# Memory keys and values in three fp32r products, with the sums of squares and the rotary key's fold ahead of the keys

## The chip, the cores and the metric

The kernel runs on one NeuronCore of one Trainium2 chip. The metric is the device time of one execution in microseconds (us). TensorE (PE in the profile) multiplies matrices, VectorE (DVE), ScalarE (ACT) and GpSimd (POOL) work elementwise, SyncE (SP) issues most DMA transfers. All engines run at the same time and wait for each other by semaphores.

## The reference, cut to what matters

One layer of an encoder for 512 prompt frames and 64 sample frames (576 columns in all), in fp32: an input projection, three branches (convolution, latent attention, attention on a memory), gates, an output projection, then a mixture of 32 experts. The part that the change touches:

```python
proj = x @ w_in                       # GLU | q latent | kv latent + rotary key | memory queries | gates
q    = rms_norm(q_down, g_qa) @ w_uq
c_kv = rms_norm(kv_down[..., :KV_LORA], g_kva)          # KV_LORA = 256
k_rot = apply_rope(kv_down[..., KV_LORA:], cos, sin)    # 32 columns
mem_k = (mem_prompt @ w_mem_k).reshape(n, 256, 4, 128)  # prompt only: 256 memory tokens, 1024 wide
mem_v = (mem_prompt @ w_mem_v).reshape(n, 256, 4, 128)
s = einsum('nthd,nmhd->nhtm', mem_q, mem_k) * 128**-0.5 # 4 heads
y_mem = einsum('nhtm,nmhd->nthd', softmax(s), mem_v)
```

`mem_k` and `mem_v` are outputs as well.

## The kernel before, in words

Everything is held transposed: features lie on the 128 partitions, frames in columns. Weights come in slots of 1024 columns through a ring of three buffers (`raw_ring`, list `ITEMS`); SyncE loads the next slot as soon as the slot three places earlier is given up (`released`). TensorE works through a list written out by hand (`JOBS`); each job has one of four pairs of PSUM banks in turn, and begins when the job four places earlier has been read out.

An fp32 product of 128 x 128 by n columns goes through TensorE as two records. The input projections avoid that with split parts. ScalarE copies a weight slot to fp32r (`high_parts`, L1214, `w_hi`), a second engine subtracts that copy from the slot (`low_part`, L512, `w_lo`), and TensorE makes three fp32r products, high by high, high by low and low by high, summed in PSUM (`product`, L757). `x` is split the same way (`x_hi`, `x_lo`). The high and low parts have two buffers each, used in turn. Which engine subtracts is fixed: VectorE for the slots named in `CONV_STEPS` and the `g0` gates, GpSimd for the others (`low_parts`). The low parts of all split slots are made in the order of the list, each after the one before it.

In front of the memory's attention the jobs are, in order: the GLU columns, `q0` to `q2`, `kv0`, `kv1`, the memory queries `mq0` to `mq3` (all split), then `kr` (the rotary key, plain fp32 from the unsplit `x`, four partial sums, L801), `mk0` (L740 through `gemm`), `kr_sum` (the fold of the four partial sums, L818), `mk1`, `q_ss` and `kv_ss` (sums of squares through a product with ones, L770), `mk2`, `mk3`, then the values `mv_0` to `mv_3` (L836), which accumulate in two PSUM banks; the first four score products of the memory's attention (`scores`, L781) go ahead of `mv_3`. Keys and values of the memory are plain fp32: 8 products of 256 columns for each key job, 4 of 512 for each slot of values.

VectorE in the same stretch makes the low parts of the projections' slots and, between them, the depthwise convolution: 31 taps for each of four channel groups, each a multiply-and-add of the padded GLU columns into the running sum (`taps`, L1522). The order is fixed: 7 taps after each low part, three adds for the sums of squares and 7 taps after the one of `mq3`, then `taps(19)`, then the norms of the latents (reciprocal L1560 and L1566, products L1563 and L1568), the rotary key (to L1580), and then the memory's attention: for each of 20 units (tile and head) a row maximum (L1589) and the normalisation (L1596, L1597), with a tap between every second pair of units.

For a unit of the attention TensorE makes the scores (L781), ScalarE the exponentials (L1282), VectorE divides by the sum, TensorE transposes the weights (L852), ScalarE moves them back (L1270) and TensorE multiplies them with the values (L872). Scores run four units ahead. ScalarE takes the exponentials of units 0 to 2 and then moves the two banks of values to SBUF (L1304) before the transposes begin.

GpSimd's program in this stretch: constants, then the DMA issues of the convolution's state, of the latents (L2054, after VectorE's norms), of the rotary key and of the memory's keys and values, and much later the splits of the branches' outputs (L2067, L2069). In the gates' stage it subtracts for most slots (L512) and adds branches (L2087, L2091).

Behind the memory's attention come the up-projections, the latent attention, the gates with the branches' output products, the output projection, the router and the experts, whose weights SyncE loads from the gates' end on.

## Time and profile before

| what | us |
|---|---|
| three timed runs | 857.51, 859.07, 860.60 (median 859.07) |
| the profiled execution's own time | 858.51 |
| its span, first to last instruction | 855.6 |
| TensorE busy | 793.8 (93%) |
| VectorE busy | 375.0 (44%) |
| ScalarE busy | 239.4 (28%) |
| GpSimd busy | 160.7 (19%) |
| mean granted TensorE clock | 0.972 |
| chain that ended last, by engine | PE 73%, DMA 18%, DVE 4%, issue 2%, SPq 2%, ACT 1% |

The busy shares are means over stages of very different kinds, so they don't say what bounds one of them. The chain of waits does: it is followed back from the last instruction, at each step to what released it. The timelines list an engine's instructions with their start, how long they took, and in square brackets the idle time in front with the engine that ended it.

### The profile page before, as it was taken

The numbers are of one execution on the slowest core, as the hardware profiler recorded it, in microseconds if no ns is written. First come the engines' busy times: TensorE is split into PE (matmuls) and PEld (weight loads), VectorE is DVE, ScalarE is ACT, GpSimd is POOL, SyncE is SP. The second block draws the span as 40 slices with busy tenths as digits, with TensorE's granted clock in tenths as the row PEclk, the third lists the DMA queues.
The fourth block names the chain that finished last, engine by engine and source line by source line (L and its number), as shares of the span: only waits on it lengthen the run. The fifth ranks groups of instructions, "written<-read, shape, count | busy, mean of one in ns | idle before, by whom it ended". The sixth has DMA issues, their size and how long they took to land.

```text
span 855.6 us, 12244 instructions
## 1 busy us (share of the span) xinstructions
PE 793.8 (93%) x4884; PEld 581.7 (68%) x4884; DVE 375.0 (44%) x676; ACT 239.4 (28%) x463; POOL 160.7 (19%) x160
## 2 busy tenths in 40 slices
PE   5999999999899999999999999998899989786894
PEld 5999986775465999999999994776333333222242
DVE  4799997866676421011101115657321111111227
ACT  5123312744677622122212232011111000000132
POOL 5000001000411343444344330002101011011020
PEclk9999999999999999999999999999899989998798
DMA  8433224213100463222221209659899999999993
GB/s 320 138 103 97 65 75 148 87 47 62 49 2 1 154 207 97 87 67 82 99 87 62 87 1 386 238 208 402 324 388 422 422 424 424 421 425 423 422 386 124
DMA packets 33427, 172.44 MB, mean 202 GB/s; under 512 B 6350, under 2 KB 6910, under 8 KB 25048
## 3 DMA queue, kind: packets, MB, share of 16 engines
q1 hardware_dynamic: 28888, 161.30, 49.6%
q0 software_dynamic: 4480, 10.34, 3.2%
q8 instruction: 39, 0.64, 0.3%
q14 instruction: 20, 0.16, 0.1%
HBM read 162.07 MB, written 15.20 MB: 207 GB/s over the span
## 4 chain that ended last, share of the span: by engine, by line
PE 73%; DMA 18%; DVE 4%; issue 2%; SPq 2%; ACT 1%; POOL 0%; POOLq 0%; ACTq 0%; DVEq 0%
PE PS L757 40%; DMA expert<-in_w_e 7%; PE PS L960 7%; DMA x_rows<-rows,tabs 6%; PE PS L1093 6%; PE PS L740 5%; PE PS L872 3%; PE PS L785 2%; DMA lnbc<-in_b_ln 2%; PE PS L852 2%; PE PS L836 2%; PE PS L916 1%; SPq L689 1%; DMA rows<-x_rows,tabs 1%; PE PS L1117 1%
## 5 line engine op out<-in xcount | busy, mean ns | idle before, releaser
L757 PE MATMUL PS<-x_hi,w_hi 128*128 128x288 f32 (+2 forms) x656 | 142.0, 298 | 9.9 <-DVE x_lo L1505 9.0
L757 PE MATMUL PS<-x_lo,w_hi 128*128 128x288 f32 (+2 forms) x656 | 141.5, 298 | 0.0
L757 PE MATMUL PS<-x_hi,w_lo 128*128 128x288 f32 (+2 forms) x656 | 141.3, 297 | 0.0
L1093 PE MATMUL PS<-expert,moe_tmp 128*64 128x512 f32 (+2 forms) x576 | 113.1, 635 | 12.8 <-DMA expert<-in_w_e 11.3
L1214 ACT ACTIVATE w_hi<-raw_ring 128x1024 fp32r<-128x1024 f32 (+1 forms) x57 | 57.1, 1001 | 214.4 <-PE PS L757 208.5
L757 PEld LDWEIGHTS PS<-x_hi,w_hi 128*128 128x128 f32 x656 | 106.2, 191 | 10.2 <-POOL w_lo L512 9.0
L757 PEld LDWEIGHTS PS<-x_lo,w_hi 128*128 128x128 f32 x656 | 106.3, 191 | 0.0
L757 PEld LDWEIGHTS PS<-x_hi,w_lo 128*128 128x128 f32 x656 | 106.3, 191 | 0.0
L512 POOL TENSOR_TENSOR w_lo<-raw_ring,w_hi 128x1024 fp32r<-128x1024 f32 (+1 forms) x33 | 70.1, 2124 | 136.2 <-ACT w_hi L1214 136.2
L1522 DVE SCALAR_TENSOR_TENSOR conv_z<-attn_tmp,wdw,conv_z 128x576 f32<-128x576 f32 x120 | 90.6, 814 | 0.3
L1093 PEld LDWEIGHTS PS<-expert,moe_tmp 128*64 128x64 f32 (+2 forms) x576 | 35.9, 135 | 78.3 <-issue 76.4
L1660 DVE TENSOR_TENSOR attn_tmp<-attn_tmp,PS 128x576 f32<-128x576 f32 x24 | 18.1, 754 | 148.7 <-PE PS L757 148.7
L1117 PE MATMUL PS<-expert,moe_tmp 128*32 128x512 f32 (+2 forms) x272 | 56.0, 656 | 3.6 <-DMA expert<-in_w_e 3.6
L1869 DVE TENSOR_TENSOR moe_tmp<-moe_tmp,PS 128x256 f32<-128x256 f32 x15 | 6.3, 422 | 106.7 <-ACT moe_tmp L1414 106.7
L512 DVE TENSOR_TENSOR w_lo<-raw_ring,w_hi 128x1024 fp32r<-128x1024 f32 x24 | 30.4, 1268 | 48.3 <-ACT w_hi L1214 47.9
L1117 PEld LDWEIGHTS PS<-expert,moe_tmp 128*32 128x32 f32 (+2 forms) x272 | 16.2, 138 | 33.6 <-issue 33.6
L1414 ACT ACTIVATE moe_tmp<-PS 128x256 f32<-128x256 f32 x15 | 5.8, 384 | 117.2 <-PE PS L1093 117.2
L1589 DVE TENSOR_REDUCE nb<-PS 128x1 f32<-128x256 f32 (+5 forms) x60 | 27.8, 464 | 20.5 <-PE PS L785 13.3
L2102 POOL DMA_INDIRECT rows<-x_rows,tabs x12 | 12.1, 1009 | 128.6 <-DMA x_rows<-rows,tabs 112.7
L1890 DVE SCALAR_TENSOR_TENSOR rows<-PS,w_slot,rows 128x1024 f32<-128x1024 f32 x12 | 15.4, 1284 | 43.3 <-PE PS L1117 43.3
L1043 PE MATMUL PS<-ident,rows 128*128 128x128 f32 x120 | 18.0, 298 | 15.6 <-DMA rows<-x_rows,tabs 12.1
L1043 PEld LDWEIGHTS PS<-ident,rows 128*128 128x128 f32 x120 | 14.2, 150 | 27.0 <-DMA rows<-x_rows,tabs 17.2
(343 smaller groups left out, 1178.2 us busy)
## 6 DMA issues: line engine op xcount, KB each, us to landing
expert<-in_w_e SPq DMA_DIRECT2D x30, 2048.0 KB, 25.2
expert<-in_w_e SPq DMA_DIRECT2D x34, 1024.0 KB, 25.1
raw_ring<-in_w_gate_t SPq DMA_DIRECT2D x24, 512.0 KB, 3.5
raw_ring<-in_w_glu_t SPq DMA_DIRECT2D x8, 512.0 KB, 4.7
raw_ring<-in_w_como_t SPq DMA_DIRECT2D x8, 512.0 KB, 3.6
heads<-in_w_out SPq DMA_DIRECT2D x1, 4096.0 KB, 13.8
x_rows<-x_tiles SPq DMA_DIRECT2D x8, 512.0 KB, 5.4
expert_out<-x_rows SPq DMA_DIRECT2D x8, 512.0 KB, 16.0
```

Source lines behind the costliest of these rows:

```text
L512: eng.tensor_tensor(WL[:, n % 2, 0:size], ring[:, i % RING, 0:size], WH[:, n % 2, 0:size].bitcast(F32), ALU.subtract).then_inc(w_lo, 1)
L740: mm = pe.matmul(half(name, s, m, n), w[:, k, :], rhs(k, s), start=(k == 0), stop=(k == nk - 1))
L757: mm = pe.matmul(half(name, s, 128, cols[s]), w[:, n % 2, at + 128 * k:at + 128 * k + 128], x[:, k, t0[s]:t0[s] + cols[s]], start=(k == 0 ...
L872: mm = pe.matmul(PS[r * w:(r + 1) * w, 4 + g % 2, 128 * c:128 * c + nr], v, PT[kind][0:nk, n % 4, 128 * j:128 * j + nr], start=(j == 0), s ...
L960: mm = pe.matmul(PS[r0:r0 + nr, 2 * (PAIR[f"c{tt}"]) + s, :], m, w[:, 512 * s:512 * s + 512], start=(k == 0 and n == 0), stop=(k == KT - 1 ...
L1043: mm = pe.transpose(PS[:, k // 4, 128 * (k % 4):128 * (k % 4) + CAP], xg[b][0:CAP, 128 * k:128 * k + 128], ident[0:CAP, 0:CAP])
L1093: mm = pe.matmul(PS[r0:r0 + nr, 2, :].rearrange("p (s f) -> p s f", s=2), xgT[:, k, r0:r0 + nr], w13[s % NB][:, :, k, :], start=(k == 0), ...
L1117: mm = pe.matmul(banks[r0:r0 + nr, h, :], turned[:, j, r0:r0 + nr], w2[s % NB][:, j, 512 * h:512 * h + 512], start=(j == 0), stop=(j == 1))
L1214: act.activation(WH[:, n % 2, 0:size], ring[:, i % RING, 0:size], ACT.Copy).then_inc(w_hi, 1)
L1522: ins = dve.scalar_tensor_tensor(dst, src, wdw[:, c, j:j + 1], dst, ALU.mult, ALU.add)
L1589: dve.tensor_reduce(nb[0:nr, n % 8:n % 8 + 1], PS[0:nr, S_BANK[n % 4], 0:nk], AX.X, ALU.max, negate=True).then_inc(max_done, 1)
L1660: dve.tensor_tensor(split(gate[:, j % 2, n, :]), split(gate[:, j % 2, n, :]), both(f"{name}_{j}"), ALU.mult).then_inc(gate_mul, 1)
```

## The change

- The memory's weight slots `mk0` to `mk3` and `mv_0` to `mv_3` join the split slots: ScalarE copies the high part of each, GpSimd subtracts the low part, TensorE makes three fp32r products for each product of before. The memory itself is split once: `MEM_HI` by ScalarE into part of the space of the unsplit `x`, `MEM_LO` by GpSimd in place.
- The high and low parts get a third buffer for these slots (`WH2`, `WL2`, also in the unsplit `x`'s space), and a table says which buffer a slot uses (`W_BUF`) and which slot must be used up before (`W_PREV`, `parts_read`). A ring slot of the memory is now given up when its low part is made.
- `kr` goes ahead of the memory queries in the jobs and in the loads, since its product reads the unsplit `x`.
- `kr_sum`, `q_ss` and `kv_ss` go ahead of `mk0`; on ScalarE their read-outs, with the loads of the square root's and the exponential's tables, go ahead of the keys' read-outs.
- GpSimd's nine subtractions stand between the issues of the convolution's state and of the latents.
- VectorE's program is unchanged.

```diff
--- before.py
+++ after.py
@@ -62,8 +62,8 @@
 JOBS = []
 for _c in range(4):
     JOBS += [f"glu_b{_c}", f"glu_a{_c}"]
-JOBS += ["q0", "q1", "q2", "kv0", "kv1", "mq0", "mq1", "mq2", "mq3", "kr",
-         "mk0", "kr_sum", "mk1", "q_ss", "kv_ss", "mk2", "mk3", "mv0", "mv1"]
+JOBS += ["q0", "q1", "q2", "kv0", "kv1", "kr", "mq0", "mq1", "mq2", "mq3",
+         "kr_sum", "q_ss", "kv_ss", "mk0", "mk1", "mk2", "mk3", "mv0", "mv1"]
 JOBS += [f"un{i}" for i in range(4)] + ["ur0", "ur1", "conv_mean"] + [f"uk{i}" for i in range(4)] + [f"uv{i}" for i in range(7)] + ["conv_var"]
 for _j in range(8):
     JOBS += [f"{_n}_{_j}" for _n in (("g0", "g1", "yc", "ym", "g2", "yx") if _j else ("g0", "g1", "g2", "yc", "ym", "yx"))]
@@ -84,7 +84,7 @@
 ITEMS = []
 for _c in range(4):
     ITEMS += [(f"glu_b{_c}", 1024, f"glu_b{_c}"), (f"glu_a{_c}", 1024, f"glu_a{_c}")]
-ITEMS += [(n, 1024, n) for n in ("q0", "q1", "q2", "kv0", "kv1", "mq0", "mq1", "mq2", "mq3")] + [("kr", 256, "kr")]
+ITEMS += [(n, 256 if n == "kr" else 1024, n) for n in ("q0", "q1", "q2", "kv0", "kv1", "kr", "mq0", "mq1", "mq2", "mq3")]
 ITEMS += [(f"mk{i}", 1024, f"mk{i}") for i in range(4)] + [(f"mv_{i}", 1024, "mv1") for i in range(4)]
 ITEMS += [("uq0", 768, "un1"), ("uq1", 768, "un3"), ("uq2", 768, "ur1"), ("uk", 1024, "uk3"), ("uv", 1024, "uv6")]
 for _j in range(8):
@@ -93,8 +93,12 @@
 ITEM = {n: i for i, (n, _, _) in enumerate(ITEMS)}
 
 
-SPLIT = [n for n, _, _ in ITEMS if n != "kr" and n[0] != "u" and n[:2] not in ("mk", "mv")]
+SPLIT = [n for n, _, _ in ITEMS if n != "kr" and n[0] != "u"]
 SP_AT = {n: i for i, n in enumerate(SPLIT)}
+W_BUF = {SP_AT["mk0"] + i: 2 - i % 3 for i in range(8)}
+W_BUF = {n: W_BUF.get(n, n % 2) for n in range(len(SPLIT))}
+W_PREV = {n: max((p for p in range(n) if W_BUF[p] == W_BUF[n]), default=None) for n in W_BUF}
+assert all(W_BUF[n] == n % 2 for n in W_BUF if n > SP_AT["mv_3"])
 
 
 
@@ -233,6 +237,10 @@
         omT = region("mla_out", BR + 2304, 2304).rearrange("p (c t) -> p c t", c=4)
         oxT = region("mem_out_T", BR + 4608, 2304).rearrange("p (c t) -> p c t", c=4)
 
+        WH2 = nc.alloc_sbuf_tensor_at("w_hi_2", [128, SLOT], F32R, offset=base + 4 * (BR + 4352))
+        WL2 = nc.alloc_sbuf_tensor_at("w_lo_2", [128, SLOT], F32R, offset=base + 4 * (BR + 5376))
+        MEM_HI = nc.alloc_sbuf_tensor_at("mem_hi", [128, KT, MT], F32R, offset=base + 4 * (BR + 2304))
+        MEM_LO = nc.alloc_sbuf_tensor_at("mem_lo", [128, KT, MT], F32R, offset=base + 4 * (QGo + 1152))
         branch = {"z": zT, "om": omT, "ox": oxT}
         BH = {n: nc.alloc_sbuf_tensor_at(f"{n}_hi", [128, 4, T], F32R, offset=base + 4 * (WFo + 2304 * i)) for i, n in enumerate(branch)}
         BL = {n: nc.alloc_sbuf_tensor_at(f"{n}_lo", [128, 4, T], F32R, offset=base + 4 * (BR + 2304 * i)) for i, n in enumerate(branch)}
@@ -482,9 +490,18 @@
 
             if name in SP_AT:
                 return (w_lo, SP_AT[name] + 1)
+            return (job_done, JOB[ITEMS[ITEM[name]][2]] + 1)
+
+        def parts_read(name):
             if name[:3] == "mv_" and name != "mv_3":
                 return (mv_used, int(name[3:]) + 1)
             return (job_done, JOB[ITEMS[ITEM[name]][2]] + 1)
+
+        def w_high(n):
+            return WH2[:, :] if W_BUF[n] == 2 else WH[:, W_BUF[n], :]
+
+        def w_low(n):
+            return WL2[:, :] if W_BUF[n] == 2 else WL[:, W_BUF[n], :]
 
         def w_item(name):
             return ring[:, ITEM[name] % RING, :]
@@ -509,7 +526,7 @@
             eng.wait_ge(w_hi, n + 1)
             if n >= 1:
                 eng.wait_ge(w_lo, n)
-            eng.tensor_tensor(WL[:, n % 2, 0:size], ring[:, i % RING, 0:size], WH[:, n % 2, 0:size].bitcast(F32),
+            eng.tensor_tensor(w_low(n)[:, 0:size], ring[:, i % RING, 0:size], w_high(n)[:, 0:size].bitcast(F32),
                               ALU.subtract).then_inc(w_lo, 1)
 
         block = ctx.enter_context(nc.Block())
@@ -752,11 +769,11 @@
                 for k in range(nk):
                     if first:
                         pe.wait_ge(x_lo, k + 1)
-                    for w, x in ((WH, xh), (WH, xl), (WL, xh)):
+                    for i, (w, x) in enumerate(((w_high(n), xh), (w_high(n), xl), (w_low(n), xh))):
                         for s in range(2):
-                            mm = pe.matmul(half(name, s, 128, cols[s]), w[:, n % 2, at + 128 * k:at + 128 * k + 128],
+                            mm = pe.matmul(half(name, s, 128, cols[s]), w[:, at + 128 * k:at + 128 * k + 128],
                                            x[:, k, t0[s]:t0[s] + cols[s]],
-                                           start=(k == 0 and w is WH and x is xh), stop=(k == nk - 1 and w is WL))
+                                           start=(k == 0 and i == 0), stop=(k == nk - 1 and i == 2))
                 mm.then_inc(job_done, 1)
 
             def proj(name, first=False, cols=(HT, HT)):
@@ -790,7 +807,7 @@
             for c in range(4):
                 proj(f"glu_b{c}", first=(c == 0))
                 proj(f"glu_a{c}", cols=GLU_A)
-            for name in ("q0", "q1", "q2", "kv0", "kv1", "mq0", "mq1", "mq2", "mq3"):
+            for name in ("q0", "q1", "q2", "kv0", "kv1"):
                 proj(name)
             w = item("kr")[:, 0:KT * ROPE].rearrange("p (k m) -> p k m", k=KT)
             begin("kr")
@@ -801,26 +818,28 @@
                         mm = pe.matmul(PS[ROPE * q:ROPE * q + ROPE, 2 * (PAIR["kr"]) + s, 0:HT], w[:, k, :],
                                        x_raw[:, k, HT * s:HT * s + HT], start=(kk == 0), stop=(kk == 1))
             mm.then_inc(job_done, 1)
+            for name in ("mq0", "mq1", "mq2", "mq3"):
+                proj(name)
             pe.wait_ge(const_ready, 4)
-            pe.wait_ge(in_mem, 48)
-
-            def mem_key(h):
-                w = item(f"mk{h}").rearrange("p (k m) -> p k m", k=KT)
-                gemm(f"mk{h}", w, lambda k, s: memT[:, k, :], KT, n=MT, halves=1)
+            begin("kr_sum")
+            pe.wait_ge(fold_ready, 1)
+            pe.wait_ge(kr_read, 1)
+            for s in range(2):
+                mm = pe.matmul(half("kr_sum", s, ROPE), fold[:, :], rp[:, 2, HT * s:HT * s + HT], start=True, stop=True)
+            mm.then_inc(job_done, 1)
+            pe.wait_ge(lat_sum, 2)
+            total("q_ss", 1, sq)
+            total("kv_ss", 1, rp)
 
             for h in range(MH):
-                mem_key(h)
-                if h == 0:
-                    begin("kr_sum")
-                    pe.wait_ge(fold_ready, 1)
-                    pe.wait_ge(kr_read, 1)
-                    for s in range(2):
-                        mm = pe.matmul(half("kr_sum", s, ROPE), fold[:, :], rp[:, 2, HT * s:HT * s + HT], start=True, stop=True)
-                    mm.then_inc(job_done, 1)
-                if h == 1:
-                    pe.wait_ge(lat_sum, 2)
-                    total("q_ss", 1, sq)
-                    total("kv_ss", 1, rp)
+                n = SP_AT[f"mk{h}"]
+                begin(f"mk{h}")
+                pe.wait_ge(w_lo, n + 1)
+                for k in range(KT):
+                    for i, (w, x) in enumerate(((w_high(n), MEM_HI), (w_high(n), MEM_LO), (w_low(n), MEM_HI))):
+                        mm = pe.matmul(half(f"mk{h}", 0, 128, MT), w[:, 128 * k:128 * k + 128], x[:, k, :],
+                                       start=(k == 0 and i == 0), stop=(k == KT - 1 and i == 2))
+                mm.then_inc(job_done, 1)
             begin("mv0")
             begin("mv1")
             for i in range(4):
@@ -829,12 +848,14 @@
                     pe.wait_ge(mem_proj, 8)
                     for n in range(LEAD):
                         scores(n)
-                w = item(f"mv_{i}").rearrange("p (k n) -> p k n", k=2)
+                v = SP_AT[f"mv_{i}"]
+                pe.wait_ge(w_lo, v + 1)
                 for kk in range(2):
                     k = 2 * i + kk
                     for m in range(2):
-                        mm = pe.matmul(half(f"mv{m}", 0, 128, 512), memT[:, k, 128 * m:128 * m + 128], w[:, kk, :],
-                                       start=(k == 0), stop=(k == KT - 1))
+                        for r, (x, w) in enumerate(((MEM_HI, w_high(v)), (MEM_HI, w_low(v)), (MEM_LO, w_high(v)))):
+                            mm = pe.matmul(half(f"mv{m}", 0, 128, 512), x[:, k, 128 * m:128 * m + 128], w[:, 512 * kk:512 * kk + 512],
+                                           start=(k == 0 and r == 0), stop=(k == KT - 1 and r == 2))
                         if k == KT - 1:
                             mm.then_inc(job_done, 1)
                 if i < 3:
@@ -1208,10 +1229,10 @@
                     n = parts[0]
                     i = ITEM[SPLIT[n]]
                     act.wait_ge(ring_full[i % RING], 16 * (i // RING + 1))
-                    if n >= 2:
-                        wait_job(act, ITEMS[ITEM[SPLIT[n - 2]]][2])
+                    if W_PREV[n] is not None:
+                        act.wait_ge(*parts_read(SPLIT[W_PREV[n]]))
                     size = ITEMS[i][1]
-                    act.activation(WH[:, n % 2, 0:size], ring[:, i % RING, 0:size], ACT.Copy).then_inc(w_hi, 1)
+                    act.activation(w_high(n)[:, 0:size], ring[:, i % RING, 0:size], ACT.Copy).then_inc(w_hi, 1)
                     parts[0] += 1
 
             high_parts("glu_b0")
@@ -1236,27 +1257,29 @@
                 act.activation(split(kvd[:, i, :]), both(f"kv{i}"), ACT.Copy).then_inc(lat_raw, 1)
                 act.wait_ge(lat_raw, i + 4)
                 act.activation(rp[:, i, :], kvd[:, i, :], ACT.Square).then_inc(lat_sq, 1)
-            for h in range(MH):
-                if h < 2:
-                    high_parts(f"mq{h + 2}")
-                wait_job(act, f"mq{h}")
-                act.activation(split(memq[:, h, :]), both(f"mq{h}"), ACT.Copy, scale=MD ** -0.5).then_inc(mem_proj, 1)
             act.wait_ge(const_ready, 4)
             wait_job(act, "kr")
             act.activation(split(rp[:, 2, :]), both("kr"), ACT.Copy).then_inc(kr_read, 1)
-
+            act.wait_ge(in_mem, 48)
+            link(act.activation(MEM_HI[:, :, :], memT, ACT.Copy))
+            for h in range(MH):
+                high_parts(("mq2", "mq3", "mk0", "mk1")[h])
+                wait_job(act, f"mq{h}")
+                act.activation(split(memq[:, h, :]), both(f"mq{h}"), ACT.Copy, scale=MD ** -0.5).then_inc(mem_proj, 1)
+
+            high_parts("mk2")
+            wait_job(act, "kr_sum")
+            act.activation(split(rp[0:32, 2, :]), both("kr_sum", 32), ACT.Copy).then_inc(kr_read, 1)
+            wait_job(act, "q_ss")
+            act.activation(split(norms[:, 0, :]), both("q_ss"), ACT.Sqrt, bias=eps[:, :], scale=1.0 / QL).then_inc(lat_std, 1)
+            wait_job(act, "kv_ss")
+            act.activation(split(norms[:, 1, :]), both("kv_ss"), ACT.Sqrt, bias=eps[:, :], scale=1.0 / KVL).then_inc(lat_std, 1)
+            act.activation(warm[:, :], eps[:, :], ACT.Exp)
             for h in range(MH):
                 wait_job(act, f"mk{h}")
                 act.activation(mkT[:, 0, h, :], half(f"mk{h}", 0, 128, MT), ACT.Copy).then_inc(mem_proj, 1)
-                if h == 0:
-                    wait_job(act, "kr_sum")
-                    act.activation(split(rp[0:32, 2, :]), both("kr_sum", 32), ACT.Copy).then_inc(kr_read, 1)
-                if h == 1:
-                    wait_job(act, "q_ss")
-                    act.activation(split(norms[:, 0, :]), both("q_ss"), ACT.Sqrt, bias=eps[:, :], scale=1.0 / QL).then_inc(lat_std, 1)
-                    wait_job(act, "kv_ss")
-                    act.activation(split(norms[:, 1, :]), both("kv_ss"), ACT.Sqrt, bias=eps[:, :], scale=1.0 / KVL).then_inc(lat_std, 1)
-                    act.activation(warm[:, :], eps[:, :], ACT.Exp)
+                high_parts(("mk3", "mv_0", "mv_1", "mv_2")[h])
+            high_parts("mv_3")
             def evac_probs(n):
                 kind, i, h = UNITS[n]
                 nr = TILES[i][1]
@@ -2050,6 +2073,9 @@
             pool.wait_ge(u_ready, 4)
             pool.dma_start(o["conv_prompt_T"], U[:, :, PSEG - 1, SEG:SEG + PAD]).then_inc(conv_out, 16)
             pool.dma_start(o["conv_sample_T"], U[:, :, PSEG, SEG:SEG + PAD]).then_inc(conv_out, 16)
+            pool.wait_ge(w_hi, SP_AT["mq2"] + 1)
+            link(pool.tensor_tensor(MEM_LO[:, :, :], memT, MEM_HI[:, :, :].bitcast(F32), ALU.subtract))
+            low_parts("mv_3")
             pool.wait_ge(ck_ready, 2)
             pool.dma_start(o["latent_T"][:, :, 0:TP], ck[:, :, 0:TP]).then_inc(lat_out, 16)
             pool.dma_start(o["latent_T"][:, :, TP:T], ck[:, :, TP + PAST:KEYS]).then_inc(lat_out, 16)
```

## Rows read from the trace of the kernel before

**Rows 1.** Chain that ended last, in order of time: start us, us, what.
```profile
99.99 19.34 PE PS L757 x145
119.32 2.08 PE PS L801 x32
121.40 3.65 PE PS L740 x16
...
131.73 6.91 PE PS L740 x32
138.63 10.30 PE PS L836 x24
...
150.66 3.45 PE PS L836 x8
...
154.78 0.44 PE PS L852 x2
```

**Rows 2.** Timeline of VectorE, 85 to 150 us: start us, us, instruction, [idle before].
```profile
111.00 19.04 DVE L1522 SCALAR_TENSOR_TENSOR conv_z<-attn_tmp,wdw,conv_z 128x576 f32<-128x576 f32 x26
132.30 3.75 DVE L1560 RECIPROCAL heads<-heads 128x576 f32<-128x576 f32 x1 [2.25 <-ACT heads L1256]
...
146.66 0.21 DVE L1580 TENSOR_TENSOR proj_tmp<-proj_tmp 32x64 f32<-32x64 f32 x1
149.41 0.86 DVE L1589 TENSOR_REDUCE nb<-PS 128x1 f32<-128x256 f32 x2 [2.54 <-PE PS L781]
```

**Rows 3.** Timeline of VectorE, 153 to 157 us.
```profile
153.24 0.81 DVE L1522 SCALAR_TENSOR_TENSOR conv_z<-attn_tmp,wdw,conv_z 128x576 f32<-128x576 f32 x1
155.69 0.42 DVE L1589 TENSOR_REDUCE nb<-PS 128x1 f32<-128x256 f32 x1 [1.64 <-PE PS L781]
```

**Rows 4.** Timeline of GpSimd, 100 to 235 us, its first row.
```profile
144.16 0.67 POOL L2054 DMA_DIRECT2D out_latent_T<-proj_tmp  x1 [77.11 <-DVE proj_tmp L1569]
```

**Rows 5.** Timeline of TensorE in the output projection, 533 to 540 us.
```profile
533.28 0.62 PE L960 MATMUL PS<-w_out_hi,merged_hi 128*128 128x512 f32 x2
533.74 0.62 PE L960 MATMUL PS<-w_out_hi,merged_lo 128*128 128x512 f32 x2
```

**Rows 6.** Costliest groups: xcount | busy us, mean ns | idle before, releaser.
```profile
L1214 ACT ACTIVATE w_hi<-raw_ring 128x1024 fp32r<-128x1024 f32 (+1 forms) x57 | 57.1, 1001 | 214.4 <-PE PS L757 208.5
```

**Rows 7.** Groups of GpSimd, shapes kept apart, same columns.
```profile
L512 POOL TENSOR_TENSOR w_lo<-raw_ring,w_hi 128x1024 fp32r<-128x1024 f32 x25 | 59.7, 2389 | 108.0 <-ACT w_hi L1214 108.0
...
L512 POOL TENSOR_TENSOR w_lo<-raw_ring,w_hi 128x512 fp32r<-128x512 f32 x8 | 10.4, 1296 | 28.2 <-ACT w_hi L1214 28.2
```

**Rows 8.** Timelines of GpSimd and VectorE, 279 to 294 us.
```profile
279.80 2.37 POOL L512 TENSOR_TENSOR w_lo<-raw_ring,w_hi 128x1024 fp32r<-128x1024 f32 x1
280.69 3.75 DVE L1647 RECIPROCAL proj_tmp<-proj_tmp 128x576 f32<-128x576 f32 x1 [4.64 <-ACT proj_tmp L1347]
...
287.79 2.42 POOL L512 TENSOR_TENSOR w_lo<-raw_ring,w_hi 128x1024 fp32r<-128x1024 f32 x1 [5.62 <-ACT w_hi L1214]
289.22 1.60 DVE L1652 TENSOR_TENSOR z_lo<-conv_z,z_hi 128x576 fp32r<-128x576 f32 x1 [1.98 <-ACT z_hi L1357]
...
293.65 0.76 DVE L1652 TENSOR_TENSOR z_lo<-conv_z,z_hi 128x576 fp32r<-128x576 f32 x1 [0.72 <-ACT z_hi L1357]
```

**Rows 9.** Timeline of all engines, 305 to 310 us.
```profile
306.62 1.42 POOL L2087 TENSOR_TENSOR attn_tmp<-attn_tmp 128x576 f32<-128x576 f32 x1 [5.17 <-DVE attn_tmp L1660]
...
306.95 2.18 DVE L512 TENSOR_TENSOR w_lo<-raw_ring,w_hi 128x1024 fp32r<-128x1024 f32 x1 [0.41 <-ACT w_hi L1214]
```

**Rows 10.** Timeline of VectorE and GpSimd, 224 to 229 us.
```profile
224.51 1.22 DVE L512 TENSOR_TENSOR w_lo<-raw_ring,w_hi 128x1024 fp32r<-128x1024 f32 x1
...
225.17 1.08 POOL L2067 CAST ox_hi<-mem_out_T 128x576 fp32r<-128x576 f32 x1 [69.06 <-ACT heads L1331]
...
227.70 0.67 POOL L2067 CAST ox_hi<-mem_out_T 128x576 fp32r<-128x576 f32 x1
```

**Rows 11.** Busy time by stretch: PE, PEld, DVE, ACT, POOL busy (instructions), PEclk, DMA.
```profile
278.00:282.00 4.00, 3.49 (x20) 3.38 (x17) 1.31 (x1) 3.75 (x5) 3.29 (x3) 0.57 0.00 0
```

## The prediction

> **What bounds the kernel now.** I read the chain of waits first, in order of time. From 100 us to the attention on the memory it is TensorE without a gap: the projections [rows 1], one product each 0.1334 us (19.34 us for 145); then `kr` for 2.08 us; keys of the memory (16 records in 3.65 us, 32 in 6.91); values (24 records in 10.30 us, 0.43 us a record, so 32 take 13.7). Whoever reads only this sees a stage bound by TensorE and expects the saved products back as time.
>
> The second view is VectorE's timeline of that stretch. It is the engine next in line, and almost as full: behind the low part of `mq3` and three adds come 26 convolution taps in one run (19.04 us from 111.00), the first reciprocal at 132.30 after a wait of only 2.25 us, and then work without a hole to 146.87 (146.66 + 0.21) [rows 2]. After another 2.54 us of waiting it takes the first row maximum at 149.41. TensorE resumes after the values at 154.78 [rows 1], VectorE takes the fifth row maximum at 155.69 after waiting 1.64 us, though its last tap was over at 154.05 [rows 3]. So VectorE's slack against TensorE in this stage is these three waits, 2.25 + 2.54 + 1.64 = 6.4 us.
>
> The third view is GpSimd's: idle for 77.11 us before 144.16 [rows 4]. That is the hole into which the change puts its subtractions, and it lies exactly on VectorE's taps.
>
> **The change part by part.**
>
> *Products.* Keys: 2 x 3.65 + 6.91 = 14.2 us become 4 x 24 fp32r products of 256 columns. The trace has 288 columns at 0.1334 us; scaled by columns 0.119. 96 products cost 11.4 to 12.8 us. Values: 13.7 us become 48 products of 512 columns; a pair of that width starts 0.46 us after the pair before it [rows 5], so 0.23 each, 11.0 us. TensorE saves 4.1 to 5.5 us, and the end of the values, with nothing late, moves from 154.1 to about 149 to 150.
>
> *`kr` ahead of the memory queries, fold and sums of squares ahead of the keys.* The same TensorE work in another order. It does make VectorE wait: the low part of `mq2` needs its high part, which needs `mq0` done, and `mq0` now comes 2.08 us later. So VectorE loses 2.1 us there; the sums of squares end some 3 us after `mq3` (from 121.40 to 131.73 there lie two keys of 3.65 and 3.0 us of fold and sums), near 124.4 instead of 131.7, so the 2.25 us wait in front of the first reciprocal goes. Net on VectorE: nothing.
>
> *ScalarE.* Eight more slot copies of 1.0 us and one of twice the width, about 2.0 us [rows 6]: 10 us on an engine that waits for TensorE's jobs here. It stays ahead of the use by two or three us per slot; if that cover went, each late slot would delay TensorE by that much, but TensorE waits for VectorE later anyway (below).
>
> *SyncE's queue.* `mq2`'s load now waits for `kr`'s products, with all of job `mq0` (48 x 0.1334 = 6.4 us) to land in; the memory's slots come free at their low parts, sooner than before. I cost it at nothing.
>
> *GpSimd.* It gets nine subtractions: eight of 1024 columns at 2.39 us and the memory's own of 2048. 512 columns take 1.30 and 1024 take 2.39 [rows 7], 2.13 ns a column, so 2048 take 4.58. Sum 8 x 2.39 + 4.58 = 23.7 us. By GpSimd's own pace that is fine: 2.4 us a slot against about 3 us of products. All nine lie between the high part of `mq2` and `mv_3`'s use on TensorE, about 147 by the times above.
>
> The question is what they do to VectorE. Three places in the trace show both engines together. A VectorE subtraction with both inputs in SBUF, issued at 289.22 while GpSimd subtracted from 287.79 to 290.21, took 1.60 us where its like takes 0.76 [rows 8]: it started 0.15 us before GpSimd's end. The low part at 306.95, beside a GpSimd add that ended at 308.04, took 2.18 us [rows 9] and not 1.22 [rows 10]: it started 0.13 before that end. A reciprocal, with one SBUF input, took 3.75 us beside GpSimd's subtraction of 279.80 [rows 8] and 3.75 alone [rows 2]: not touched. The other way round, a GpSimd cast issued at 225.17 during a VectorE subtraction that ended at 225.73 took 1.08 us and not 0.67 [rows 10]. So whoever starts first keeps the other out for the whole instruction. The taps read two tensors from SBUF (the padded GLU columns and the running sum); no row shows a tap beside a subtraction, add or cast of GpSimd. Bounds for one GpSimd subtraction: VectorE loses nothing (as the reciprocal) or its whole length but 0.15 us (as the two subtractions). I take the second, since a tap is like those in its inputs, and keep the first for a rival.
>
> The Trainium skill, page "SBUF — State Buffer", section "Who interferes with whom", states it generally: a VectorE instruction with two SBUF inputs contends with a GpSimd instruction that reads SBUF, and the second to issue is blocked for the whole of the first. The rows above agree for subtractions; by the page the taps too would be shut out, and no run here shows it yet.
>
> *The sum.* VectorE loses 23.7 - 9 x 0.15 = 22.35 us, all of it in contended work (the low parts, the adds and the taps: with 22 us more these last from 130.0 to about 152, past GpSimd's last subtraction). With +2.1 and -2.25 from the reordering, its norms end not at 146.87 but at 169.1, and the first row maximum follows at once, 19.7 us late. From there to readiness for the fifth it takes 154.05 - 149.41 = 4.64 us: 173.7 against 155.69, **+18.1 us**. TensorE finishes the values near 150 and idles some 20 us. After less than that (the sparse end of the second attention) its granted clock was 0.57 over 278 to 282 [rows 11], which is 3.4 of the 4 us at the lower of its two levels. I estimate half of as much lost at the restart, 1.7 us, bounds 0 and 3.4. Behind this stage everything hangs on this start: the second attention, the gates and the expert loads, which wait for the gates' end, move by the same amount. 18.1 + 1.7 = 19.8 on the profiled execution's own 858.51 us: **878 us**. That execution lies 0.6 us under the median of 859.07, inside the spread of 857.51 to 860.60.
>
> The memory's subtraction and VectorE's low part of `mq2` wait for the same high part. Whichever comes first, a low part of `mq2` or `mq3` is ready under 1 us late for TensorE (4.58 + 1.22 after a copy of 1.0 against 6.4). It is covered by the idle 20 us behind; without that it would cost its 0.7 us.
>
> **Rivals.**
>
> *Faster: the taps are not shut out.* For it: no row shows a tap blocked, and the reciprocal was not. Against: both contended subtractions. Then VectorE's norms still end at 146.9, the fifth row maximum is due at 151.5 instead of 155.69 (-4.2), TensorE ends 4.1 to 5.5 earlier, and ScalarE takes three exponentials ahead of the two evacuations of the values, which gives back about 1: **855 us**. It decides from the point where the nine subtractions cost VectorE under 4.2 of their 22.35 us, a fifth.
>
> *GpSimd starves.* If VectorE's run of taps keeps GpSimd out instead, the memory's subtraction still gets in while VectorE waits for `mq2`, but the low part of `mk0` comes only behind the taps, at 130.0 + 2.1 + 4.4 + 2.4 = 139. TensorE would be ready for it at 121.40 + 3.0 (fold and sums ahead), so it is 14.6 late and saves 4.8 by its cheaper products: +10, **868 us**. For it: the taps issue back to back. Against: the cast of 225.17 waited only for the one instruction in progress.
>
> *The products are not cheaper.* Fp32r at 0.23 for 512 columns speaks against it, and it would not show: TensorE is 20 us off the path by the forecast.
>
> **How the numbers follow.** Forecast 0.79, own range 872 to 885 (loss per subtraction between 2.0 and 2.4 us, clock between 0 and 3.4); starved GpSimd 0.07; faster 0.10; a small loss of lock time that lands near the old time 0.04. Slower 0.88, same 0.02, faster 0.10; 0.3% (2.6 us) is about what a measurement tells here. The range for 8 in 10: 864 to 885, which takes in the starved case and leaves the faster one out.
>
> **What would show it.** Right: taps between the low part of `mq2` and about 147 us that last up to 3 us instead of 0.81 [rows 3], GpSimd's subtractions of 2.4 to 3.1 us between them, the first reciprocal near 154 (132.30 + 22), the first row maximum near 169, TensorE idle between the values (near 150) and the first transposes (near 171) with VectorE named as releaser. Wrong: taps of 0.81 us beside GpSimd's subtractions, a first row maximum at 147, and a time near 855; or taps undisturbed and TensorE waiting for GpSimd's low part of `mk0`, near 868.

## The result, and the profile after

The changed kernel takes 880.12 us (median; 877.45 to 882.54 over four runs) against 858.68 (857.51 to 860.6): ratio 1.0234, 95% interval 1.0209 to 1.026. Its profiled execution took 877.45 us, 18.9 more than that of before. (One run of e6 below, of 900.72 us, fell into a slower state and is left out of its ratio.) The page of the changed kernel: the span, TensorE's busy row, and the engines' shares of the chain that ended last.

```profile
span 875.7 us, 12373 instructions
...
PE 788.8 (90%) x4932; PEld 586.0 (67%) x4932; DVE 395.9 (45%) x676; ACT 248.5 (28%) x472; POOL 189.3 (22%) x169
...
PE 65%; DMA 17%; DVE 11%; issue 2%; SPq 2%; ACT 1%; POOL 0%; POOLq 0%; ACTq 0%; DVEq 0%
```

TensorE is busy 5.0 us less than before, and the span is 20.1 us longer. VectorE's part of the chain went from 4% to 11%, though it gained no instruction. Its timeline in the changed kernel (start us, us, instruction, how many, [idle before]; L1545 is a tap, L1583 the norms' reciprocal, L1612 a row maximum):

```profile
103.84 1.23 DVE L529 TENSOR_TENSOR w_lo<-raw_ring,w_hi 128x1024 fp32r<-128x1024 f32 x1 [2.35 <-ACT w_hi L1235]
104.99 9.54 DVE L1545 SCALAR_TENSOR_TENSOR conv_z<-attn_tmp,wdw,conv_z 128x576 f32<-128x576 f32 x7
...
117.03 2.83 DVE L1579 TENSOR_TENSOR heads<-heads 128x576 f32<-128x576 f32 x1
...
119.79 34.05 DVE L1545 SCALAR_TENSOR_TENSOR conv_z<-attn_tmp,wdw,conv_z 128x576 f32<-128x576 f32 x26
153.76 3.75 DVE L1583 RECIPROCAL heads<-heads 128x576 f32<-128x576 f32 x1
168.11 0.21 DVE L1603 TENSOR_TENSOR proj_tmp<-proj_tmp 32x64 f32<-32x64 f32 x1
168.24 0.74 DVE L1612 TENSOR_REDUCE nb<-PS 128x1 f32<-128x256 f32 x2
...
174.10 0.42 DVE L1612 TENSOR_REDUCE nb<-PS 128x1 f32<-128x256 f32 x1 [1.23 <-PE PS L798]
```

The same 26 taps that took 19.04 us [rows 2] take 34.05. The wait ahead of the reciprocal is gone, and still it starts 21.5 us later; the fifth row maximum moves from 155.69 [rows 3] to 174.10. Two shorter victims lie ahead: seven taps that took 5.19 us take 9.54, and an add of 0.76 takes 2.83. Their rows in the kernel before:

```profile
102.46 5.19 DVE L1522 SCALAR_TENSOR_TENSOR conv_z<-attn_tmp,wdw,conv_z 128x576 f32<-128x576 f32 x7
...
110.32 0.76 DVE L1556 TENSOR_TENSOR heads<-heads 128x576 f32<-128x576 f32 x1
```

The durations of those 26 taps (ns, least, median, greatest):

```profile
L1545 DVE SCALAR_TENSOR_TENSOR conv_z<-attn_tmp,wdw,conv_z x26: 804/809/2959, 119.8 to 153.0; 128x576 f32<-128x576 f32 x26
```

The median tap is what it was. The lost time sits in a few taps, the longest of them 2.15 us over the median; 15.01 us are seven times that. In the same stretch GpSimd makes seven subtractions of 1024 columns (the second of the pair at 115.84, one at 124.13, five from 130.07); its first of that pair meets the add, and the memory's own meets the seven taps. e1 and e2 below test whether this is the cause.

```profile
103.90 5.63 POOL L2077 TENSOR_TENSOR mem_lo<-heads,mem_hi 128x2048 fp32r<-128x2048 f32 x1 [36.59 <-ACT w_hi L1235]
115.84 6.28 POOL L529 TENSOR_TENSOR w_lo<-raw_ring,w_hi 128x1024 fp32r<-128x1024 f32 x2 [6.30 <-DVE w_lo L529]
124.13 3.03 POOL L529 TENSOR_TENSOR w_lo<-raw_ring,w_hi 128x1024 fp32r<-128x1024 f32 x1 [2.02 <-ACT w_hi L1235]
...
130.07 14.39 POOL L529 TENSOR_TENSOR w_lo<-raw_ring,w_hi 128x1024 fp32r<-128x1024 f32 x5 [2.92 <-ACT w_hi L1235]
```

TensorE in the changed kernel (L840 keys, L857 values, L873 the attention's first transposes, L757 the first job behind the attention). Starts of neighbouring products lie 0.12 us apart in the keys and 0.23 in the values; they end near 149.8, where rows 1 have 154.1, and then TensorE has nothing for 22.7 us.

```profile
125.84 0.28 PE L840 MATMUL PS<-mem_hi,w_hi 128*128 128x256 f32 x1
125.96 0.28 PE L840 MATMUL PS<-mem_lo,w_hi 128*128 128x256 f32 x1
...
148.28 0.39 PE L857 MATMUL PS<-w_hi,mem_hi 128*128 128x512 f32 x1
148.51 0.39 PE L857 MATMUL PS<-w_lo,mem_hi 128*128 128x512 f32 x1
...
149.42 0.39 PE L857 MATMUL PS<-w_hi,mem_lo 128*128 128x512 f32 x1
172.52 0.69 PE L873 MATMUL PS<-ident,heads 128*128 128x128 f32 x2 [22.71 <-ACT heads L1327]
...
197.48 17.73 PE L757 MATMUL PS<-proj_tmp,raw_ring 128*128 128x288 f32 x72 [0.47 <-ACT mem_out_T L1320]
```

The releaser named is ScalarE's move of the values, but that one stands in ScalarE's queue behind exponentials that wait for VectorE's first row maximum: the last releaser is not the cause. The answering row of before for the job behind the attention, from TensorE's timeline:

```profile
178.12 17.73 PE L740 MATMUL PS<-proj_tmp,raw_ring 128*128 128x288 f32 x72 [0.47 <-ACT mem_out_T L1297]
```

So the attention starts 17.7 us late (172.52 against 154.78) and ends 19.4 late. Between the two lies the clock. Busy time by stretch in the changed kernel (us, PE busy, granted clock, DMA share, GB/s):

```profile
150.00:160.00 10.00, 0.00 (x0) 0.62 0.00 0
160.00:170.00 10.00, 0.00 (x0) 0.50 0.20 66
170.00:175.00 5.00, 2.48 (x10) 0.50 0.24 93
175.00:180.00 5.00, 5.00 (x34) 0.88 0.30 119
180.00:185.00 5.00, 5.00 (x37) 1.00 0.00 0
```

### The profile page after: what moved, and what is told of

Its sections match the earlier page's. It is cut to its first block, busy times and chain, and to the rows that moved or that the text cites. A ratio compares the mean times of both kernels' runs of the same rounds, so it can differ in the third digit from the quotient of the medians.

```text
span 875.7 us, 12373 instructions
## 1 busy us (share of the span) xinstructions
PE 788.8 (90%) x4932; PEld 586.0 (67%) x4932; DVE 395.9 (45%) x676; ACT 248.5 (28%) x472; POOL 189.3 (22%) x169
## 4 chain that ended last, share of the span: by engine, by line
PE 65%; DMA 17%; DVE 11%; issue 2%; SPq 2%; ACT 1%; POOL 0%; POOLq 0%; ACTq 0%; DVEq 0%
PE PS L774 37%; DMA expert<-in_w_e 7%; PE PS L981 6%; DMA x_rows<-rows,tabs 6%; PE PS L1114 5%; DVE conv_z L1545 5%; PE PS L757 3%; PE PS L893 3%; DMA lnbc<-in_b_ln 2%; PE PS L802 2%; PE PS L873 2%; SPq L706 1%; PE PS L937 1%; PE PS L1138 1%; DMA rows<-x_rows,tabs 1%
## 5 line engine op out<-in xcount | busy, mean ns | idle before, releaser
L1235 ACT ACTIVATE w_hi<-raw_ring 128x1024 fp32r<-128x1024 f32 (+1 forms) x65 | 65.4, 1007 | 215.8 <-PE PS L774 207.6
L529 POOL TENSOR_TENSOR w_lo<-raw_ring,w_hi 128x1024 fp32r<-128x1024 f32 (+1 forms) x41 | 93.1, 2271 | 148.2 <-ACT w_hi L1235 141.2
L1114 PE MATMUL PS<-expert,moe_tmp 128*64 128x512 f32 (+2 forms) x576 | 109.4, 612 | 12.6 <-DMA expert<-in_w_e 11.1
L1545 DVE SCALAR_TENSOR_TENSOR conv_z<-attn_tmp,wdw,conv_z 128x576 f32<-128x576 f32 x120 | 109.9, 973 | 0.3
L1683 DVE TENSOR_TENSOR attn_tmp<-attn_tmp,PS 128x576 f32<-128x576 f32 x24 | 18.1, 753 | 148.8 <-PE PS L774 148.8
L1612 DVE TENSOR_REDUCE nb<-PS 128x1 f32<-128x256 f32 (+5 forms) x60 | 27.7, 463 | 20.3 <-PE PS L802 15.0
```

Source lines behind the costliest of these rows:

```text
L529: eng.tensor_tensor(w_low(n)[:, 0:size], ring[:, i % RING, 0:size], w_high(n)[:, 0:size].bitcast(F32), ALU.subtract).then_inc(w_lo, 1)
L1114: mm = pe.matmul(PS[r0:r0 + nr, 2, :].rearrange("p (s f) -> p s f", s=2), xgT[:, k, r0:r0 + nr], w13[s % NB][:, :, k, :], start=(k == 0), ...
L1235: act.activation(w_high(n)[:, 0:size], ring[:, i % RING, 0:size], ACT.Copy).then_inc(w_hi, 1)
L1545: ins = dve.scalar_tensor_tensor(dst, src, wdw[:, c, j:j + 1], dst, ALU.mult, ALU.add)
L1612: dve.tensor_reduce(nb[0:nr, n % 8:n % 8 + 1], PS[0:nr, S_BANK[n % 4], 0:nk], AX.X, ALU.max, negate=True).then_inc(max_done, 1)
L1683: dve.tensor_tensor(split(gate[:, j % 2, n, :]), split(gate[:, j % 2, n, :]), both(f"{name}_{j}"), ALU.mult).then_inc(gate_mul, 1)
```

## The experiments

All ten runs, read at the same places (start us of VectorE's first row maximum, of TensorE's first transposes of the attention, of the job behind it):

| kernel | row max | transposes | behind | median us | ratio (95%) |
|---|---|---|---|---|---|
| before | 149.41 | 154.78 | 178.12 | 858.68 | |
| changed | 168.24 | 172.52 | 197.48 | 880.12 | 1.0234 (1.0209 to 1.026) |
| e1_read_load | 166.84 | 171.12 | 196.37 | 877.87 | 1.0198 (1.016 to 1.0235) |
| e2_write_load | 150.02 | 155.39 | 178.73 | 858.56 | 0.9979 (0.996 to 0.9999) |
| e3_low_by_act | 146.60 | 150.88 | 175.77 | 859.27 | 0.9992 (0.9972 to 1.0012) |
| e4_low_by_dve | 158.70 | 162.98 | 187.92 | 870.82 | 1.012 (1.0084 to 1.0155) |
| e5_order_only | 150.10 | 155.48 | 178.82 | 860.23 | 0.9994 (0.9974 to 1.0014) |
| e6_act_low_fewer_taps | 145.12 | 149.80 | 173.14 | 857.67 | 0.9959 (0.9943 to 0.9976) |
| e7_act_dve_balanced | 146.63 | 151.31 | 174.65 | 868.91 | 1.0091 (1.0072 to 1.0109) |
| e8_warm_gap | 167.98 | 192.06 | 215.35 | 896.81 | 1.042 (1.039 to 1.0449) |
| e9_balanced_queue | 146.00 | 150.68 | 174.02 | 857.91 | 0.9972 (0.9955 to 0.9989) |
| e10_warm_gap_46 | 169.06 | 173.34 | 196.69 | 877.69 | 1.0192 (1.0169 to 1.0215) |

Ratios of e1 to e10 are to runs of the kernel before beside them (medians 859.93 to 860.49).

**e1, e2: is it GpSimd's reading?** Theory: GpSimd's subtractions keep VectorE's taps out. Rival: the reordering or the new products delay VectorE, or any work on GpSimd would. So the kernel before gets nothing of the change but a load on GpSimd, at the changed kernel's places: ten subtractions of the split input into a free region, or 25 memsets.

```diff
+            for at, count in (("hi", 2), ("lo", 2), ("mq3", 1), ("mk0", 5)):      # memsets: 5, 5, 2, 13
+                ...
+                for _ in range(count):
+                    link(pool.tensor_tensor(DUMMY, XH[:, 0:2, 0:512].bitcast(F32), XL[:, 0:2, 0:512].bitcast(F32), ALU.subtract))
+                    # e2 in its place: link(pool.memset(DUMMY, 0.0))
```

e1: 

> The kernel before, with GpSimd work added that nothing uses: ten subtractions of 1024 columns of x_hi and x_lo into a free region, at the moments at which the changed kernel makes its nine; the products are those of before. Theory (GpSimd operations that read SBUF shut the taps out for their whole length): VectorE loses 10 x 2.24 = 22.4 us, first row maximum at 146.9 + 22.4 - 2.25 = 167, fifth at 171.7 against 155.69, +16.0, and 1.6 us at the lower clock: 876 us. Rival (the taps are not shut out, the changed kernel is slow through its split products or their order): 859 us, taps of 0.74 us a piece.

e2: 

> The kernel before with 25 memsets of 1024 columns on GpSimd (0.95 us each, 23.7 us) at the same moments, writing into the same region and reading nothing from SBUF. Theory (only operations of GpSimd that read SBUF shut out an instruction with two SBUF inputs): 859 us, 26 taps in 19.0 us. Rival (any work of GpSimd in SBUF shuts the taps out): 876 us as with the subtractions.

VectorE with the subtractions beside it, then with the memsets:

```profile
118.67 33.77 DVE L1524 SCALAR_TENSOR_TENSOR conv_z<-attn_tmp,wdw,conv_z 128x576 f32<-128x576 f32 x26
152.36 3.74 DVE L1562 RECIPROCAL heads<-heads 128x576 f32<-128x576 f32 x1
```

```profile
111.60 19.04 DVE L1524 SCALAR_TENSOR_TENSOR conv_z<-attn_tmp,wdw,conv_z 128x576 f32<-128x576 f32 x26
132.91 3.75 DVE L1562 RECIPROCAL heads<-heads 128x576 f32<-128x576 f32 x1 [2.27 <-ACT heads L1258]
```

The load that reads stretches the taps as the change does and costs 1.98% of the time without one new product. The load that only writes, 25 us long, leaves them at 19.04 and the time where it was. It is GpSimd's reading that shuts the taps out, not GpSimd's being busy. e1 also did what the change did to the seven taps (9.47 us).

**e3: the change without GpSimd.** The eight low parts and the memory's own are plain copies on ScalarE (the subtraction is left out, so the low parts are not differences).

```diff
+                    if SP_AT["mk0"] <= n <= SP_AT["mv_3"]:
+                        act.wait_ge(w_lo, n)
+                        act.activation(w_low(n)[:, 0:size], ring[:, i % RING, 0:size], ACT.Copy).then_inc(w_lo, 1)
...
-            low_parts("mv_3")
```

> The changed kernel with the low parts of the memory and of its eight weight slots made by ScalarE as plain copies in place of GpSimd's subtractions (that leaves the subtraction out; the products and their number stay), so that GpSimd is idle beside the taps. Theory: taps undisturbed, TensorE bound again and 4 to 5.5 us quicker at the end of the values, ScalarE's queue gives back one or two: 855 us (853 to 858). Rival (split products or the new order are themselves slow): above 870 us.

The taps are free again (26 in 19.05 us), the fifth row maximum comes at 151.79, 3.9 us earlier than before, and yet the time is the same: the expected gain of some 4 us is missing. TensorE, and its clock by stretch:

```profile
150.88 0.44 PE L873 MATMUL PS<-ident,heads 128*128 128x128 f32 x2 [2.04 <-ACT heads L1331]
...
175.77 19.41 PE L757 MATMUL PS<-proj_tmp,raw_ring 128*128 128x288 f32 x72 [0.47 <-ACT mem_out_T L1324]
```

```profile
150.00:152.00 2.00, 1.12 (x7) 0.98 0.00 0
152.00:154.00 2.00, 2.00 (x8) 0.50 0.86 332
154.00:156.00 2.00, 2.00 (x13) 0.67 0.49 197
174.00:176.00 2.00, 1.53 (x11) 0.95 0.00 0
176.00:178.00 2.00, 2.00 (x5) 0.50 0.00 0
178.00:180.00 2.00, 2.00 (x8) 0.70 0.00 0
```

TensorE ends its values early, waits 2.04 us for VectorE, and the clock falls to its lower level behind that wait and again behind the attention. The attention takes 24.89 us instead of 23.34. Of 3.9 us at the start 2.4 are left at the attention's end (175.77 against 178.12) and 0.7 behind the next jobs (19.41 us for what took 17.73). The second fall follows a wait of only 0.47 us, which left the clock at 1.00 in the kernel before and in e6, so it is not this kernel's own (see the last section). I had not priced VectorE's own queue as the next bound: it works from 104.62 to the first row maximum at 146.60 without a hole.

**e4: the subtractions on VectorE.** The other engine that can subtract, with the same 33 taps round them.

```diff
+                if item == "mq2":
+                    dve.tensor_tensor(MEM_LO[:, :, :], memT, MEM_HI[:, :, :].bitcast(F32), ALU.subtract).then_inc(mem_low, 1)
...
+            for item, n in (("mk0", 4), ("mk1", 6), ("mk2", 4), ("mk3", 2), ("mv_0", 3), ("mv_1", 3), ("mv_2", 3), ("mv_3", 1)):
+                low_part(dve, SP_AT[item])
+                taps(n)
```

> The changed kernel with the memory's nine subtractions on VectorE, between the same 33 taps, and GpSimd idle there. Theory: VectorE works 8 x 1.15 + 2.4 = 11.6 us more in place of losing 21.4 us to the lock; fifth row maximum 11.6 - 4.2 = 7.4 us later than before, with 0 to 1.7 us of lower clock 866 to 868 us. Rival (VectorE is just too full and what GpSimd does beside it costs little): the work moved onto it comes on top, about 892 us.

```profile
144.20 3.75 DVE L1589 RECIPROCAL heads<-heads 128x576 f32<-128x576 f32 x1
...
164.56 0.43 DVE L1618 TENSOR_REDUCE nb<-PS 128x1 f32<-128x256 f32 x1 [1.23 <-PE PS L799]
```

The subtraction costs 1.23 us here and 2.28 for the memory's, half of GpSimd's, and locks nobody out: half of the loss goes (+8.9 us at the fifth row maximum where 7.4 were expected, +1.2% in time, a little above the range). Of the 1.5 us above the forecast 1.23 are the wait for TensorE's scores in the row shown, which the forecast left out.

**e5: the order alone**, with the keys and values in plain fp32.

```diff
-JOBS += [..., "mq0", "mq1", "mq2", "mq3", "kr", "mk0", "kr_sum", "mk1", "q_ss", "kv_ss", "mk2", "mk3", "mv0", "mv1"]
+JOBS += [..., "kr", "mq0", "mq1", "mq2", "mq3", "kr_sum", "q_ss", "kv_ss", "mk0", "mk1", "mk2", "mk3", "mv0", "mv1"]
```

> The order of the changed kernel (rotary key, fold and sums of squares ahead of the keys) with the keys and values still made in plain fp32 from the raw weights, so without a copy or a subtraction more. Theory (the order only takes VectorE's wait of 2.25 us for the square roots away; TensorE then ends its values at about 154 as before, and is the bound): first reciprocal at about 132.1 without a wait, norms done near 146.6, first row max waits for the scores at about 148 to 149, attention begins at about 154, time 858 to 860, ratio 0.997 to 1.001. Rival (the reorder itself costs, by the fold and the sums standing at the end of TensorE's queue where VectorE's three additions are late): TensorE waits some 2 us for the sums ahead of the keys, and the time is 861 to 862.

```profile
133.23 3.74 DVE L1558 RECIPROCAL heads<-heads 128x576 f32<-128x576 f32 x1
...
150.10 0.85 DVE L1587 TENSOR_REDUCE nb<-PS 128x1 f32<-128x256 f32 x2 [2.31 <-PE PS L781]
```

No wait ahead of the reciprocal, but the taps began 3 us later (114.27 against 111.00), so it is 0.9 later than in rows 2; time unchanged.

**e6: e3 with 11 taps fewer ahead of the norms** (they follow the attention). If VectorE was e3's bound, the saved products must now show.

```diff
-            taps(19)
+            taps(8)
```

> The kernel with the low parts as ScalarE copies (they are not differences, the subtraction is left out), and 11 of the 26 taps ahead of the norms put behind the memory attention. Theory (there VectorE, not TensorE, began the attention, at 150.9 after an idle TensorE whose clock then fell to half, and so the 4 to 5 us that the products save were not seen): 11 taps of 0.73 us less bring the last rotary addition from 146.6 to about 138.6, the first row max waits for the scores at about 144.5, TensorE goes from the values to the transposes at about 149 without a gap and at full clock, the attention ends near 172.5 against 178.1 before, and the time is 853 to 855, ratio 0.993 to 0.995. Rival (the products save nothing that reaches the end, or the taps moved make conv_mean late): the attention ends earlier but conv_mean waits for VectorE at about 192, and the time stays at 858 to 860.

```profile
149.80 0.44 PE L873 MATMUL PS<-ident,heads 128*128 128x128 f32 x2 [0.69 <-ACT heads L1331]
...
173.14 17.73 PE L757 MATMUL PS<-proj_tmp,raw_ring 128*128 128x288 f32 x72 [0.47 <-ACT mem_out_T L1324]
191.25 1.24 PE L787 MATMUL PS<-proj_tmp,ones 128*128 128x288 f32 x4 [0.39 <-DVE proj_tmp L1646]
```

TensorE goes on after 0.69 us, keeps its clock (17.73 us again), and is 5.0 us early behind the attention. The time falls by 0.41% (0.24 to 0.57), some 3.5 us: the products' saving is real, and VectorE's queue with the lower clock behind its wait had hidden it in e3. The 853 to 855 us that I expected were not reached. `conv_mean` waits only 0.39 us for the moved taps, and the last up-projections still begin 4.3 us early (205.59 against 209.91); but their first eight matmuls take 5.37 us, 1.7 more than in the profile of before, a difference that the last section takes up.

**e7, e9: a version that computes everything.** e4's subtractions on VectorE, between them the rotary key and the queries' norm; the latents' norm and 14 taps (e9: 12) go behind the attention, `conv_mean` two jobs later.

```diff
+            low_then("mk2")
+            ...                                   # the rotary key
+            link(dve.reciprocal(norms[:, 0, :], norms[:, 0, :]))
+            low_then("mk3")
...
             attend(0, MEM_LAST, lambda n: taps(n % 2))
+            latent()
```

> The changed kernel with the nine subtractions on VectorE, two thirds of the taps behind them put behind the attention (14 more there), the latents' norm behind the attention as well, the rotary key and the queries' norm between the subtractions, and conv_mean two jobs later on TensorE. Theory (what decides is how much VectorE has queued ahead of the first row maxima: 11.5 us of subtractions more, 14 taps of 0.73 and 5.8 us of the latents' norm less, so 4.5 us less than before): first row max near 146 to 148, attention begins at 150 to 151, ends near 174.5, time 855 to 857, ratio 0.994 to 0.998. Rival (VectorE has no room behind the attention either: TensorE waits there for conv_sum, ck or the second rotation for the same 10 to 16 us): attention begins as early, but the scores of the second attention begin 5 us or more late and the time is 860 to 866.

The attention began and ended as forecast (151.31, 174.65), and the time is 8 us worse. VectorE's row for the key rows' copy, and GpSimd's DMA issues:

```profile
185.67 3.62 DVE L1656 COPY heads<-proj_tmp 32x6656 f32<-32x6656 f32 x1 [7.82 <-issue]
```

```profile
178.15 0.67 POOL L2098 DMA_DIRECT2D out_latent_T<-proj_tmp  x1 [109.84 <-DVE proj_tmp L1621]
...
180.30 0.77 POOL L2104 DMA_DIRECT2D out_mem_k_T<-heads  x1
```

The copy overwrites what the memory keys' store reads; that store stands in GpSimd's queue behind the latents' store, which waits for the norm I had moved. A moved step had taken a queue of another engine with it. e9 puts the memory's stores first (and subtracts the mean behind the second rotation; it moves two taps, not the three of its text):

```diff
+            pool.wait_ge(mem_proj, 10)
+            pool.dma_start(o["mem_k_T"], mkT[:, 0]).then_inc(mem_out, 16)
+            pool.dma_start(o["mem_v"], mv[:, 0]).then_inc(mem_out, 16)
             pool.wait_ge(ck_ready, 2)
```

> The kernel with the subtractions on VectorE, its work spread round the attention, with three changes more: GpSimd issues the memory keys' and values' stores ahead of the latents' (so that they no longer stand behind its wait for the latents' norm, which had held VectorE for 7.8 us and ScalarE as long), three taps more go ahead of the attention, and the mean's subtraction goes behind the second rotation. Theory (that store queue was what ate the earlier attention): the attention begins at about 151.3 and ends near 174.7, the key rows' copy begins at 178 without a wait, conv_mean at about 198, the second attention's scores at about 210 against 213.4 before, time 856 to 858.5, ratio 0.994 to 0.998. Rival (VectorE's 20 us moved behind the attention are themselves too much there): conv_mean or the scores wait for VectorE by 4 us or more, and the time is 860 to 863.

```profile
171.64 3.73 DVE L1618 RECIPROCAL heads<-heads 128x576 f32<-128x576 f32 x1
...
177.25 3.62 DVE L1656 COPY heads<-proj_tmp 32x6656 f32<-32x6656 f32 x1
```

The copy follows without a wait (three things changed at once, so what each gave back is not separated), and the kernel is faster than the one before by 0.28% (0.11 to 0.45): 857.91 against 860.27 us. Of the 4.1 us that it leads by behind the attention a little over half reaches the end. The second attention's scores begin at 212.49, where I expected 210; the profile of before has 213.42. Two falls of the clock took the rest of the lead in this execution: 1.5 us behind the attention, where the clock went to 0.50 (over 174 to 176) after the wait in the row below, and 1.7 in the eight matmuls ahead of those scores. That 0.9 us of lead there stand beside 2.4 in the medians lies in part in the profile of before (last section).

```profile
174.02 24.78 PE L758 MATMUL PS<-proj_tmp,raw_ring 128*128 128x288 f32 x88 [0.47 <-ACT mem_out_T L1323]
```

**e8, e10: the price of the clock.** Matmuls that nobody reads fill TensorE's gap in the changed kernel.

```diff
+            for _ in range(88):                   # e10: 46
+                pe.matmul(PS[:, 3, 0:HT], ones[:, :], memq[:, 0, 0:HT], start=True, stop=True)
```

> The changed kernel with 88 matmuls that nobody reads, of 128x288 into a free bank, behind the values: they fill the 22.7 us in which TensorE has nothing to do. Theory (of the 20 us that the change costs, some 1.7 are the lower clock of TensorE after its idle time, the rest is VectorE's lateness): the attention begins at 172.5 as in the changed kernel, at a granted clock of 1.0 in 172 to 180, ends about 1.6 us earlier (near 195.9 against 197.5), time about 878.5, ratio 1.021 to 1.022. Rival (the clock costs nothing, since VectorE paces the memory attention): the attention ends at 197 to 197.5 in spite of the full clock, time 880.

e8's filler was twice too long (176 records in 42.84 us; I had taken a matmul for one record), held the attention back to 192.06 and says nothing of the time. e10 has the right length.

> The changed kernel with 46 instead of 88 matmuls that nobody reads, at the 0.485 us of one that the run with 88 showed: 22.3 us, as long as TensorE's gap. Theory (the lower clock after the gap costs 1.6 us, the difference of 24.96 and 23.3 us for the memory attention without and with the clock kept up): attention begins at 172.5, ends at 195.9, time about 878.4, ratio 1.020 to 1.022. Rival (the clock's share is given back behind the attention): attention ends at 195.9 but the time stays 880, ratio 1.0234.

```profile
173.34 0.44 PE L875 MATMUL PS<-ident,heads 128*128 128x128 f32 x2 [0.45 <-ACT heads L1329]
...
196.69 17.73 PE L757 MATMUL PS<-proj_tmp,raw_ring 128*128 128x288 f32 x72 [0.47 <-ACT mem_out_T L1322]
```

```profile
170.00:175.00 5.00, 4.55 (x23) 1.00 0.15 43
175.00:180.00 5.00, 5.00 (x38) 1.00 0.47 184
```

With the clock at 1.00 throughout the attention takes 23.35 us, as before (23.34), against 24.96 in the changed kernel: the lower clock costs 1.6 us there. In this execution the attention began 0.8 us later, so only 0.8 is left at 196.69; the ratio is 1.0192, below the changed kernel's, with overlapping intervals, so the price is read from the attention and not from the time.

## Why the prediction was right

The forecast was 878 us (1.022 of the median before); measured were 880.12 and 1.0234. By its steps:

- **Products**: 0.119 and 0.23 us each were forecast, 0.12 and 0.23 measured; the values end at 149.8, forecast 149 to 150. Right, and e6 shows that this saving exists. TensorE's only wait in this stage was 0.38 us for the low part of `mq3` (forecast under 1 us); ScalarE and SyncE, costed at nothing, cost nothing there.
- **Order**: nothing net was forecast. e5 shows +0.9 us at the reciprocal and no change in time.
- **The lock**: VectorE was to lose 22.35 us; it lost 4.35 + 2.07 + 15.01 = 21.4 (seven taps, an add, 26 taps), 2.14 us for a subtraction of 1024 columns where 2.24 were forecast. e1 against e2 show the mechanism by itself. The second engine to issue waits for the first in both directions: GpSimd's nine take 29.3 us, not 23.7, and the memory's subtraction of 103.90 took 5.63 instead of an estimated 4.58, while VectorE's low part of 103.84 was under way. The Trainium skill, page "SBUF — State Buffer", section "Who interferes with whom", has the rule with both halves, that reading GpSimd instructions contend and that those which only write don't; e1 (26 taps in 33.77 us) and e2 (19.04) agree.
- **Dates**: first reciprocal 153.76 (forecast 154), first row maximum 168.24 (169.1), fifth 174.10 (173.7), so +18.4 against +18.1; TensorE's gap from 149.8 to 172.52 (150 to 171). That the fifth fits so well is partly luck: the first was 0.9 us earlier than forecast, and VectorE then waited 1.23 us for scores of TensorE, which restarted only at 172.52 and at the lower clock; the sum had no such wait. The transposes begin 4.28 us after the first row maximum, since ScalarE's exponentials and its move of the values lie between, and the profile names ScalarE as releaser, not VectorE as forecast.
- **Clock**: 1.7 us forecast, 1.6 by e10. The mechanism was right, the size luck: 1.7 was the middle of bounds of 0 and 3.4 taken from another stage.
- **Behind it**: 19.8 us were forecast on the profiled execution; its time grew by 18.9, its span by 20.1, the medians by 21.4. The attention ended 19.4 late, so about the whole delay went through to the end.

The rival without a lock was given 855 us. e3, which is that case but for its copies on ScalarE, measured 859.27: the fifth row maximum came when the rival had it (151.79 against 151.5), but its sum took that earlier start as time and lacked the clock's fall behind a TensorE that waits 2.04 us. The starved GpSimd did not occur: TensorE waited for no low part of the memory.

## What to carry to other kernels

An idle GpSimd is not free room for a subtraction while VectorE runs instructions with two SBUF inputs: price each reading GpSimd instruction at nearly its whole length on VectorE (2.14 of 2.39 us here), or give it to VectorE, where it took half as long. A saving on a busy engine is worth what the next engine's queue ahead of the same point allows, and a lower clock behind a wait can take some of the rest (1.6 us in e3). When a step is moved, follow every queue that waits for its result, stores on another engine included.
